# Streamed weights stored in the order of the kernel's chunks, one contiguous run per partition and chunk

### What is the reference?

```python
for l in range(DEPTH):                                  # DEPTH = 2
    sh1, sc1, ga1, sh2, sc2, ga2 = adaln(c, w_mod[l], b_mod[l])
    csh1, csc1, cga1, csh2, csc2, cga2 = adaln(c_ctx, w_mod[l], b_mod[l])
    cols_c = split_columns(modulate(rms_norm(ctx, g_norm1[l]), csh1, csc1) @ w_in[l])
    cols_x = split_columns(modulate(rms_norm(x, g_norm1[l]), sh1, sc1) @ w_in[l])
    # gated linear attention, conformer, short convolution and pooling on the columns
    x = x + ga1 * (jnp.concatenate([y_gla_x, y_loc_x], axis=-1) @ w_out[l])
    # ctx likewise, in the first layer only; then top-2-of-32 experts a token:
    #   (silu(gt) * up) @ w_out[e], with gt, up = split(xb @ w_in[e])
    x = x + ga2 * hier_moe(m_x, *moe_p).reshape(bsz, seq, d)
return rms_norm(x, g_final)
```

### What was edited?

The host cuts `w_mod`, `w_in`, `w_out` and `expert_w_out` into the chunks that the kernel loads and stores them so that each partition's part of a chunk is one contiguous run; `expert_w_in` had that form already. The transfers keep their sizes, destinations, order and waits, and the bytes that land in each slot are the same. Runs of 4, 2 and 1 KB become runs of 16 KB (9 KB for the chunk of `w_in` that is 288 columns wide). The first chunk of `w_in` is still loaded in two halves of 8 KB a partition.

```diff
+WIN = [(C_CONF, C_SC), (C_SC, C_XP), (C_XP, N_IN), (C_Q, C_G), (C_G, C_CONF)]
+def in_chunks(name, a):
+    if name == "w_mod":
+        first = a[:, :, 0:2 * D].reshape(DEPTH, P, KT, 2, 4, 256).transpose(0, 4, 1, 2, 3, 5)
+        rest = a[:, :, 2 * D:].reshape(DEPTH, P, KT, 8, 512).transpose(0, 3, 1, 2, 4)
+        return np.concatenate([first.reshape(DEPTH, 4, P, -1), rest.reshape(DEPTH, 8, P, -1)], axis=1)
+    if name == "w_in":
+        rows = a.reshape(DEPTH, KT, P, N_IN).transpose(0, 2, 1, 3)
+        return np.concatenate([rows[:, :, :, u:v].reshape(DEPTH, -1) for u, v in WIN], axis=1)
+    if name == "w_out":
+        return a.reshape(DEPTH, 2, 4, P, D)[:, ::-1].transpose(0, 1, 3, 2, 4).reshape(DEPTH, 2, P, 4 * D)
+    if name == "expert_w_out":
+        return a.reshape(DEPTH, NE, 4, P, D).transpose(0, 1, 3, 2, 4).reshape(DEPTH, NE, P, 4 * D)
+    return a
...
-        wmod = [t_in["w_mod"][l].rearrange("(p k) n -> p k n", k=KT) for l in range(DEPTH)]
-        win = [t_in["w_in"][l].rearrange("(k p) n -> p k n", k=KT) for l in range(DEPTH)]
-        wout = [t_in["w_out"][l].rearrange("(k p) n -> p k n", p=P) for l in range(DEPTH)]
+        wmod = t_in["w_mod"]
+        wout = t_in["w_out"]
+        def win(l, n):
+            a, b = [P * KT * sum(v - u for u, v in WIN[0:i]) for i in (n, n + 1)]
+            return t_in["w_in"][l, a:b].rearrange("(p k n) -> p k n", p=P, k=KT)
-        ewout = t_in["expert_w_out"].rearrange("l e (k p) n -> (l e) p k n", k=4)
+        ewout = t_in["expert_w_out"].rearrange("l e p (k n) -> (l e) p k n", k=4)
...
-                    if key[1] == "mod" and n < 4:
-                        src = wmod[key[0]][:, :, 0:2 * D].rearrange("p k (i q c) -> p k i q c", i=2, q=4)[:, :, :, n, :]
-                        dst = dst.rearrange("p k (i c) -> p k i c", i=2)
-                    elif key[1] == "mod":
-                        src = wmod[key[0]][:, :, n * 512:(n + 1) * 512]
+                    if key[1] == "mod":
+                        src = wmod[key[0], n].rearrange("p (k n) -> p k n", k=KT)
                     elif key[1] == "win":
-                        src = win[l][:, :, WIN[n][0]:WIN[n][1]]
+                        src = win(l, n)
                     else:
-                        src = wout[l][:, 4 * (1 - n):4 * (1 - n) + 4, :]
+                        src = wout[l, n].rearrange("p (k n) -> p k n", k=4)
...
-        a = _np.ascontiguousarray(inputs[name])
+        a = _np.ascontiguousarray(in_chunks(name, _np.asarray(inputs[name])))
```

More of the change, by code:

```diff
@@ L594, in norm_base @@
             return sum(TILES + LAYER_T[i] for i in range(l)) + TILES * n
-        wmod = [t_in["w_mod"][l].rearrange("(p k) n -> p k n", k=KT) for l in range(DEPTH)]
-        win = [t_in["w_in"][l].rearrange("(k p) n -> p k n", k=KT) for l in range(DEPTH)]
-        wout = [t_in["w_out"][l].rearrange("(k p) n -> p k n", p=P) for l in range(DEPTH)]
-        WIN = [(C_CONF, C_SC), (C_SC, C_XP), (C_XP, N_IN), (C_Q, C_G), (C_G, C_CONF)]
+        wmod = t_in["w_mod"]
[3 more added lines that the diff above has]
+            return t_in["w_in"][l, a:b].rearrange("(p k n) -> p k n", p=P, k=KT)
         ewin = t_in["expert_w_in"].rearrange("l e (p h k) n -> (l e) h p (k n)", h=2, k=4)
-        ewout = t_in["expert_w_out"].rearrange("l e (k p) n -> (l e) p k n", k=4)
+        ewout = t_in["expert_w_out"].rearrange("l e p (k n) -> (l e) p k n", k=4)
         def slot_view(key):
```

### Where does the old version spend its time?

The page is one execution under the profiler, slowest core; times in us unless marked ns, Lnnn a source line. Parts: engine busy times, 40 slices in busy tenths (PEclk is TensorE's granted clock), DMA queues, the critical chain, the costliest instruction groups (busy, mean ns, idle before and its releaser), DMA issues.

```text
span 1386.3 us, 31515 instructions
## 1 busy us (share of the span) xinstructions
PE 1177.8 (85%) x12667; PEld 646.8 (47%) x12668; DVE 591.4 (43%) x1350; ACT 202.4 (15%) x431; POOL 216.6 (16%) x387
## 2 busy tenths in 40 slices
PE   6999999989999997899996799997887666887665
PEld 3446454455555554455453685554443333443332
DVE  2391154357777765676765551544111010111002
ACT  3103311340000000000000324132000000000001
POOL 3105011011111111111111320102111010111000
PEclk9999999999999999999999999998998887999887
DMA  9921584799999999999999675879999999999995
GB/s 336 321 94 62 212 304 130 277 391 374 415 420 421 418 417 421 420 417 418 421 419 413 222 271 187 314 306 357 419 419 416 417 422 419 418 418 422 417 419 227
DMA packets 106192, 485.55 MB, mean 350 GB/s; under 512 B 8986, under 2 KB 27810, under 8 KB 90016
## 3 DMA queue, kind: packets, MB, share of 16 engines
q1 hardware_dynamic: 97696, 471.62, 85.0%
q0 software_dynamic: 6416, 9.42, 2.0%
q10 hardware_dynamic: 2032, 3.84, 0.8%
HBM read 485.92 MB, written 4.23 MB: 354 GB/s over the span
## 4 chain that ended last, share of the span: by engine, by line
PE 61%; SPq 13%; DMA 10%; DVE 6%; issue 5%; ACT 4%; DVEq 0%; POOL 0%; ACTq 0%; POOLq 0%
PE bank L1805 14%; SPq L892 12%; PE bank L1830 8%; PE bank L1501 7%; PE bank L1820 6%; PE bank L1682 6%; DMA ring<-in_expert_w_out 5%; DMA work<-in_expert_w_out 5%; PE bank L1602 4%; PE bank L1394 3%; DVE resid L1933 2%; ACT msb L1124 2%; PE bank L1811 2%; PE bank L1518 2%; PE bank L1568 1%
## 5 line engine op out<-in xcount | busy, mean ns | idle before, releaser
L1805 PE MATMUL bank<-ring,msb 128*32 128x256 f32 x3456 | 224.9, 404 | 67.6 <-DMA ring<-in_expert_w_in 47.2
L1933 DVE TENSOR_TENSOR resid<-bank,resid 128x512 f32<-128x512 f32 x376 | 233.1, 682 | 95.2 <-PE bank L1830 95.2
L1124 ACT ACTIVATE msb<-bank 128x256 f32<-128x256 f32 (+2 forms) x190 | 69.0, 364 | 868.2 <-PE bank L1805 769.7
L1805 PEld LDWEIGHTS bank<-ring,msb 128*32 128x32 f32 x3456 | 109.4, 114 | 171.3 <-issue 61.6
L2219 DVE COPY msb<-bank 128x256 f32<-128x256 f32 x85 | 35.6, 419 | 261.9 <-PE bank L1771 261.7
L1081 POOL COPY work<-work 128x256 f32<-128x256 f32 x86 | 34.2, 398 | 656.2 <-issue 335.6
L1820 PE MATMUL bank<-ring,msb 128*32 128x256 f32 x1728 | 110.5, 398 | 29.2 <-DMA ring<-in_expert_w_out 20.3
L1830 PE MATMUL bank<-work 32*128 32x256 f32 x1376 | 105.9, 425 | 5.1 <-DVE msb L2242 4.6
L1071 POOL DMA_INDIRECT work<-h_rows,gidx x86 | 88.8, 1033 | 76.6 <-POOL gidx L1068 67.4
L1501 PE MATMUL bank<-actT,ring 128*128 128x256 f32 (+1 forms) x320 | 97.2, 466 | 0.5 <-ACT actT L1180 0.5
L1830 PEld LDWEIGHTS bank<-work 32*128 32x128 f32 x1376 | 66.4, 198 | 48.7 <-issue 32.5
(11 more groups left out here) (292 smaller groups left out, 1148.4 us busy)
## 6 DMA issues: line engine op xcount, KB each, us to landing
ring<-in_expert_w_in SPq DMA_DIRECT2D x80, 2048.0 KB, 25.2
ring<-in_expert_w_out SPq DMA_DIRECT2D x40, 2048.0 KB, 28.2
ring<-in_w_mod SPq DMA_DIRECT2D x24, 2048.0 KB, 12.2
states<-in_expert_w_in SPq DMA_DIRECT2D x21, 2048.0 KB, 27.1
work<-in_expert_w_out SPq DMA_DIRECT2D x21, 2048.0 KB, 28.1
actT<-in_expert_w_in SPq DMA_DIRECT2D x20, 2048.0 KB, 23.3
ring<-in_w_in SPq DMA_DIRECT2D x7, 2048.0 KB, 12.6
ring<-in_w_out SPq DMA_DIRECT2D x4, 2048.0 KB, 8.2
```

The lines of the kernel that those rows point to most:

```text
L1124: return act.activation(o, i, func, **kw)
L1805: ins = mm(PS[1][q, 0:256], xeT[:, c % 2, BLK * (c // 2):BLK * (c // 2 + 1)], w[k][:, 256 * g:256 * (g + 1)], start=c == 0, stop=c == KT - 1)
L1933: ins = tt(v, PS[4 + g].rearrange("p (t n) -> p t n", t=2), v, ALU.add)
```

### What were the times without the change?

| What | Value |
|---|---|
| time, median of 3 runs | 1389.33 us (1388.03 to 1390.4) |
| span of the profiled execution | 1386.3 us |
| TensorE busy with matmuls | 1177.8 us (85%) |
| VectorE busy | 591.4 us (43%) |
| read from HBM | 485.92 MB |
| packets of the queue that streams the weights | 97,696, 471.62 MB, 85.0% of 16 engines' span |

### What happened to the run time?

The edit saved 1.0% of the run time.

The kernel takes 1374.99 us (median of 4 runs, 1373.04 to 1377.28) in place of 1389.42 us (median of 4 runs, 1388.03 to 1390.4). The ratio is 0.9899, with a 95% interval from 0.988 to 0.9918. The profiled execution spans 1371.2 us against 1386.3 us before.

The account below looks back on a forecast made before the run. The prediction took the weight stream to bound both expert stages; fewer `expert_w_out` packets would save at most 18 us, of which about two thirds, 12 us, were counted, with nothing from other weights: 1377 us, between 1365 and 1391 us.

Parts of the forecast that it names:

- Where the stream binds: Both expert stages, 450 + 411 us: the weight stream fills the sixteen DMA engines (share 1.01) at 416 to 419 GB/s.
- Nothing from the attention stages: Attention stages and first 60 us: savings on `w_mod`, `w_in` and `w_out` lie off the path and count for nothing.
- 2% for the faster stream: Expert stages: 384 packets instead of 768 save 0.3 us an expert, at most 18 us over 450 + 411 us.
- 0.8 ns a packet: Cost per packet over sixteen engines, from 3072 packets in 17.1 us against 768 in 15.2 us for 6.29 MB.
- took off a third: Of at most 18 us, about two thirds, 12 us, kept: first share not from full stream, TensorE partly limits first expert stage.
- The feared other side: Stream stays at 416 to 419 GB/s, longer packets delay token-row gathers, costing about 3 us: 1392 us; chance of slower 0.10.

### Why was the prediction right, and where its sizes were off?

**The main cause.** The gain comes from `expert_w_out` alone. In the expert stages all sixteen DMA engines are full and TensorE waits for weights, and one third of the bytes, which came in runs of 4 KB, now comes in runs of 16 KB. Fewer packets carry the same bytes, and the stream moves 424 to 426 GB/s in place of 416 to 419. With the new layout of `expert_w_out` alone the kernel took 1375.27 us; with the whole change 1374.99 us; before 1389.42 us. With the other three weights alone it took 1389.58 us, against 1389.19 us for the kernel before, timed again beside it.

**It is the number of packets.** When the 16 KB of a partition stayed together in HBM but were cut into runs of 4 KB by filling, the kernel took 1387.4 us at 415 to 420 GB/s, which is the time and the rate of before; with runs of 2 KB it took 1404.6 us at 409 to 412 GB/s. TensorE itself does not account for the gain: the mean granted clock was 0.956 of full speed both in the changed kernel and with the runs of 4 KB, and with the other three weights alone TensorE was busy 1173.0 us, nearly the 1171.1 us of the changed kernel, without any gain. The mean of the two windows from 320 to 520 us and from 1040 to 1190 us gives for one expert's 6.29 MB:

| Runs of `expert_w_out` | Packets an expert | GB/s | us an expert | Time, us |
|---|---|---|---|---|
| 16 KB | 384 | 425 | 14.80 | 1374.99 |
| 4 KB, next to each other | 768 | 417.5 | 15.07 | 1387.4 |
| 2 KB, next to each other | 1280 | 410.5 | 15.33 | 1404.6 |

The first step costs 0.27 us for 384 packets, 0.7 ns a packet over the sixteen engines together; the second 0.26 us for 512, 0.5 ns. That a packet costs less in the second step is not shown: the two windows of one run differ by 2 to 5 GB/s, and by the times and packets of the whole kernels both steps come to 0.5 ns (12.4 us for 23,680 packets, 17.2 us for 31,745). Spread over sixteen engines, one engine spends an estimated 8 to 11 ns more for each further packet.

The Trainium skill ("DMA: Bandwidth & Descriptors", section "Why small descriptors are slow (HBM only)") names a fixed overhead of about 3 cycles for each packet. At the 850 MHz that the Trainium skill gives on the same page under "Where 436 GB/s comes from" that would be an estimated 3.5 ns on one engine. The direction agrees with these runs, but the 8 to 11 ns found here are two to three times as much. No run shows whether those cycles run at that clock, or whether a packet there is a packet of the trace.

**Where the stream binds.** The prediction took the expert stages, some 450 and 411 us, as bound by the stream. That held: at unchanged bytes 417.5/425 makes 1.8% of 861 us, 15 us, and the span fell by 15.1 us, about 7 us in the first expert stage and about 8 us in the second. By the same 1.8% the stages would have given 7.9 and 7.3 us; the difference of about 1 us in each is not explained.

**Nothing from the attention stages.** The prediction counted nothing for the faster loads of `w_mod`, `w_in` and `w_out`. That held: with these three alone the load rate from 10 to 20 us rose from 344 to 422 GB/s, and the ratio of the times was 0.9998 (0.9986 to 1.0011).

**Two sizes that were off, against each other.** The prediction estimated 2% for the faster stream, 0.8 ns a packet, from a stretch in which the engines were only partly full (share 0.68). The full stream showed 1.8%: 0.7 ns by the rates, 0.5 ns by the whole times. It then took off a third, in part since TensorE, busy 92% of the time in the first expert stage, might take over as the limit. That did not happen: the DMA share stayed at 1.01 there, and the stage became shorter by 7 of the 7.9 us that 1.8% of 450 us gives. So 12 us was forecast, and 14.4 us was measured: the mechanism was right, but the two errors partly cancelled, and that the number came so close is in part luck.

**The feared other side.** Longer packets might have held up the small gathers of token rows. In the median they did not: from issue to landing a gather took (the last number, in us) before and after

```profile
work<-h_rows,gidx POOLq DMA_INDIRECT x86, 6.8
...
work<-h_rows,gidx POOLq DMA_INDIRECT x86, 6.9
```

Some other small loads did land later, most of all one of 24 KB, the bias `b_mod`:

```profile
bmod<-in_b_mod ACTq DMA_DIRECT2D x1, 24.0 KB, 7.4
...
bmod<-in_b_mod ACTq DMA_DIRECT2D x1, 24.0 KB, 28.4
```

With the other three weights alone it took 27.8 us, and the time of the kernel did not move. Why it lands later was not tested.

### What carries over to other kernels?

Where the DMA engines are full and the compute engine waits for weights, look at the runs that a transfer is cut into before anything else: even with only a third of the bytes in runs of 4 KB, 1.8% of the stream was lost here, and a layout by the host, one contiguous run for each partition, gets it back without touching the program's order. Where nothing waits for the weights the same layout buys nothing, however much the load rate rises: from 10 to 20 us the engines were full too (share 1.13 before, 1.01 after), and the time did not move. Estimate the gain as the packets that go away times a cost for each, and take that cost from stretches at full share: the stretch at share 0.68 gave 0.8 ns, the full stream 0.5 to 0.7.

### What did the runs show of the hardware that was not expected?

The issue of a transfer itself could take long when the weights came in short runs. In the kernel before, an issue on the sync engine took up to 12.6 us, as the list by tile shows (duration in ns, min/median/max):

```profile
L892 SPq DMA_DIRECT2D states<-in_expert_w_in x21: 327/333/12601, 303.6 to 1335.6; - x21
```

In the changed kernel:

```profile
L910 SPq DMA_DIRECT2D states<-in_expert_w_in x21: 328/333/342, 301.9 to 1311.7; - x21
```

and with `expert_w_out` in runs of 2 KB the median for another slot went up to 7 us:

```profile
L914 SPq DMA_DIRECT2D actT<-in_expert_w_in x20: 327/7090/13220, 288.4 to 1351.2; - x20
```

These stalls made up most of the 13% of the chain before that stood under the sync engine's queue, and they are gone from the chain of the changed kernel; yet the time fell by only 1.0%, since the engines were full (share 1.01) in the expert stages before and after. The chain named the place at which the stream pushed back, not a cost that could be saved. The time to landing, counted from the issue, misleads in the same way: on the chain, the transfers of expert weights that ended the waits took 34 to 35 us before and up to 42.85 us after, in a faster kernel. The issue no longer stalls and comes earlier, so a chunk stands longer in the queue: the last issue in the first two lists above was at 1311.7 us in place of 1335.6, 24 us earlier, in a kernel that became 15 us shorter. The longest time to landing on the chain of the changed kernel (start us, us, what):

```profile
1134.01 42.85 DMA work<-in_expert_w_out
```
